# Alternating differential and latent heads, and a gate broadcast inside the head sequence

**Profile.** One profiled execution on the slowest core, in us unless ns is written; L12 is line 12 of the kernel. 1 busy time (PEld: TensorE's weight loads), 2 busy tenths in 40 slices (PEclk: granted clock), 3 DMA queues, 4 the chain that ended last, 5 costly groups with the idle time before them and its releaser, 6 DMA issues.

```text
span 2508.0 us, 32535 instructions
## 1 busy us (share of the span) xinstructions
PE 2384.0 (95%) x12232; PEld 1725.8 (69%) x12232; DVE 923.0 (37%) x2481; ACT 478.7 (19%) x1216; POOL 243.9 (10%) x276
## 2 busy tenths in 40 slices
PE   6999997999999869999999999999999999999993
PEld 3555554676666569999999999999944444444441
DVE  4555555675655432222222222222222222222222
ACT  1121212343333211111111111111111111111112
POOL 0000003010110110000100101010010101000001
PEclk8999997999999979999999999999999999999997
DMA  9222224011110078677777788888899999999984
GB/s 363 83 79 73 72 81 136 1 47 47 31 57 26 33 266 292 224 249 243 254 255 255 258 273 277 269 279 292 293 336 353 352 352 357 360 352 350 358 302 151
DMA packets 276419, 547.52 MB, mean 218 GB/s; under 512 B 11518, under 2 KB 45908, under 8 KB 274364
## 3 DMA queue, kind: packets, MB, share of 16 engines
q1 hardware_dynamic: 261888, 507.48, 57.2%
q0 software_dynamic: 13104, 37.64, 6.3%
q10 hardware_dynamic: 1292, 0.57, 0.1%
HBM read 506.48 MB, written 39.17 MB: 218 GB/s over the span
## 4 chain that ended last, share of the span: by engine, by line
PE 62%; DMA 1%; issue 0%; POOL 0%; DVE 0%; SPq 0%; POOLq 0%; DVEq 0%
PE scores L1262 23%; PE scores L1303 16%; PE bank L1280 11%; PE bank L1323 8%; PE scores L1235 2%; PE bank L1246 1%; PE bank L1294 1%; DMA arena<-in_g_final_dram 0%; DMA x_acc<-arena 0%; POOL arena L1101 0%; DVE arena L1723 0%; DMA arena<-x_hat,arena 0%; SPq L1013 0%; POOLq L838 0%; DVEq L937 0%
## 5 line engine op out<-in xcount | busy, mean ns | idle before, releaser
L1262 PE MATMUL scores<-arena 128*128 128x136 f32 (+10 forms) x4352 | 574.2, 293 | 0.0
L1262 PEld LDWEIGHTS scores<-arena 128*128 128x128 f32 x4352 | 570.8, 196 | 0.0
L1303 PE MATMUL scores<-arena 128*128 128x512 f32 x960 | 420.5, 591 | 0.0
L1303 PEld LDWEIGHTS scores<-arena 128*128 128x128 f32 x960 | 179.1, 189 | 215.9 <-issue 215.9
L1280 PE MATMUL bank<-arena 128*128 128x136 f32 (+10 forms) x2176 | 291.4, 292 | 0.0
L1280 PEld LDWEIGHTS bank<-arena 128*128 128x128 f32 x2176 | 285.1, 189 | 0.0
L1323 PE MATMUL bank<-arena 128*128 128x512 f32 x480 | 213.7, 592 | 0.0
L1688 DVE TENSOR_SCALAR arena<-scores,arena 128x136 f32<-128x136 f32 (+10 forms) x136 | 51.2, 376 | 404.8 <-PE scores L1262 404.8
L486 PE MATMUL scores<-arena 128*128 128x512 f32 (+2 forms) x512 | 185.9, 523 | 3.9 <-ACT arena L553 3.9
L486 PEld LDWEIGHTS scores<-arena 128*128 128x128 f32 x512 | 97.4, 192 | 86.5 <-issue 57.8
L1423 ACT ACTIVATE arena<-arena 128x136 f32<-128x136 f32 (+10 forms) x136 | 45.0, 331 | 583.9 <-DVE arena L1688 583.9
(11 more groups left out here) (266 smaller groups left out, 2253.7 us busy)
## 6 DMA issues: line engine op xcount, KB each, us to landing
arena<-in_w_gate_up_dram SPq DMA_DIRECT2D x128, 2048.0 KB, 8.9
arena<-in_w_down_dram SPq DMA_DIRECT2D x64, 2048.0 KB, 9.0
arena<-in_w_ada_dram SPq DMA_DIRECT2D x33, 512.0 KB, 3.8
arena<-in_b_gate_up_dram SPq DMA_DIRECT2D x15, 1024.0 KB, 10.0
arena<-in_x_dram SPq DMA_DIRECT2D x17, 512.0 KB, 3.8
arena<-in_w_ada_dram SPq DMA_DIRECT2D x4, 2048.0 KB, 18.7
arena<-in_b_down_dram SPq DMA_DIRECT2D x15, 512.0 KB, 12.3
arena<-in_w_in_dram SPq DMA_DIRECT2D x3, 2048.0 KB, 21.5
```

The lines of the kernel that those rows point to most:

```text
L1262: m = pe.matmul(bank[j % 4][:, half * 256:half * 256 + n], w_slot[j // JP][:, k, lo:lo + 255:2], xT[:, k, 0:n], start=(k == 0), stop=(k == ...
L1303: m = pe.matmul(bank[q][:, :], xT[:, k, 0:P], w_slot[q][:, k, :], start=(k == 0), stop=(k == KD - 1))
```

**Starting point.**

- median of three runs: 2516.09 us (2509.99 to 2523.93)
- the profiled execution's own time: 2509.91 us
- its span: 2508.0 us
- TensorE matmul busy (PE): 2384.0 us, 95%
- VectorE busy (DVE): 923.0 us, 37%
- ScalarE busy (ACT): 478.7 us, 19%
- GpSimd busy (POOL): 243.9 us, 10%
- mean granted TensorE clock: 0.965

**Reference program.**

```python
# latent heads
p = jax.nn.softmax(sc, axis=-1);  o_mla = einsum('bhqk,bhkd->bhqd', p, v)
# differential heads: q, k have two halves
p = jax.nn.softmax(sc, axis=-1)
w = p[:, :, 0] - lam * p[:, :, 1]
o_diff = rms_norm(einsum('bhqk,bhkd->bhqd', w, v), g_subln) * (1.0 - lambda_init)
mix = jnp.concatenate([o_mla, o_diff], axis=-1) @ w_out
x = x + gt1 * mix
h = rms_norm(x, g_norm2) * (1.0 + sc2) + sh2
y = moe_ffn(h, ...)          # top 4 of 32 experts
x = rms_norm(x + gt2 * y, g_final)
```

**Modification.** Within a group the units now run as differential head 0, latent 0, differential 1, latent 1, and so on, and after the fourth pair latent 4 to 7. Before, the four differential heads came first. The numbers of items and units follow from the new order, and the steps tied to the last differential head (`sq`, `headnorm`, the early parts of the last tile's output projection) move to later indices. The gate's broadcast becomes two steps of the list, after the units with index 3 and 4 of the first group, each with one bank (bank 7) and one evacuation; the diagonals are written at the first of them.

```diff
+UNITS = (HM, 0, HM + 1, 1, HM + 2, 2, HM + 3, 3, 4, 5, 6, 7)
+ITEMS = [(u, half) for u in UNITS for half in range(1 if u < HM else 2)]
 def item(s, u):
-    return 16 * s + (2 * HD + u if u < HM else 2 * (u - HM))
+    return len(ITEMS) * s + ITEMS.index((u, 0))
 def unit_number(s, u):
-    return (HM + HD) * s + (HD + u if u < HM else u - HM)
+    return len(UNITS) * s + UNITS.index(u)
 def attention_plan():
-    units = [(s, u) for s in range(NS) for u in (*range(HM, HM + HD), *range(HM))]
+    units = [(s, u) for s in range(NS) for u in UNITS]
     ...
-    second = (..., (10, "rank"), (11, "slots"))
-    early = ((7, "oTd"), (8, "mixd0"), (9, "mixd1"), (9, "oTm"), (11, "mixm0"), (11, "mixm1"))
-    heads = ((HD + 1, "sq", 0), (HD + 2, "headnorm", 0), (HD + 3, "sq", 1), (HD + 4, "headnorm", 1))
+    second = (..., (10, "rank"), (10, "slots"))
+    early = ((8, "oTm"), (9, "mixm0"), (9, "mixm1"), (10, "oTd"), (11, "mixd0"), (11, "mixd1"))
+    heads = ((8, "sq", 0), (9, "headnorm", 0), (9, "sq", 1), (10, "headnorm", 1))
     ...
+        if n in (3, 4):
+            put("gate", n - 3, 0)
 # GpSimd
-                pool.wait_ge(s_gt1ev, 2)
+                pool.wait_ge(s_m7ev, misc_of["gate", 1] + 1)
 # TensorE
-                pe.wait_ge(s_gt1, 1 + KD)
-                for h in range(2):
-                    m = pe.matmul(bank[6 + h][:, :], ones, o_sb[:, 0, 0, h * 512:(h + 1) * 512], start=True, stop=True)
-                m.then_inc(s_gt1T, 1)
-                pe.wait_ge(s_gt1ev, 2)
+                    elif kind == "gate":
+                        pe.wait_ge(s_gt1, 1 + KD)
+                        b = misc(misc_of[kind, i])
+                        pe.matmul(b[:, :], ones, o_sb[:, 1, 0, i * 512:(i + 1) * 512], start=True, stop=True).then_inc(s_m7, 1)
 # VectorE
-                for k in range(KD):
-                    v.tensor_scalar(o_sb[:, 0, 0, k * P:(k + 1) * P], ident, mods[:, 16 + k:17 + k], None, ALU.mult).then_inc(s_gt1, 1)
-                v.wait_ge(s_gt1T, 1)
-                for h in range(2):
-                    v.tensor_copy(xh[:, h * 512:(h + 1) * 512], bank[6 + h][:, :]).then_inc(s_gt1ev, 1)
-                v.wait_ge(s_gt1ev, 2)
+                    elif kind == "gate":
+                        if i == 0:
+                            for k in range(KD):
+                                v.tensor_scalar(o_sb[:, 1, 0, k * P:(k + 1) * P], ident, mods[:, 16 + k:17 + k], None,
+                                                ALU.mult).then_inc(s_gt1, 1)
+                        v.wait_ge(s_m7, misc_of[kind, i] + 1)
+                        v.tensor_copy(xh[:, i * 512:(i + 1) * 512], bank[7][:, :]).then_inc(s_m7ev, 1)
```

More of the change, by code:

```diff
@@ L110, in turned @@
     return (2, 3) if kind == "oT" and i == NT - 1 else tuple(range(KD))
+UNITS = (HM, 0, HM + 1, 1, HM + 2, 2, HM + 3, 3, 4, 5, 6, 7)
+ITEMS = [(u, half) for u in UNITS for half in range(1 if u < HM else 2)]
 def item(s, u):
-    return 16 * s + (2 * HD + u if u < HM else 2 * (u - HM))
+    return len(ITEMS) * s + ITEMS.index((u, 0))
 def unit_number(s, u):
-    return (HM + HD) * s + (HD + u if u < HM else u - HM)
+    return len(UNITS) * s + UNITS.index(u)
 def unit_of(n):
-    s, r = divmod(n, 16)
-    return s, (r - 2 * HD if r >= 2 * HD else HM + r // 2)
+    s, r = divmod(n, len(ITEMS))
+    return s, ITEMS[r][0]
 def attention_plan():
-    units = [(s, u) for s in range(NS) for u in (*range(HM, HM + HD), *range(HM))]
+    units = [(s, u) for s in range(NS) for u in UNITS]
     alone = ((1, "oT"), (3, "mix0"), (4, "mix1"), (6, "norm"), (7, "xT"), (8, "router"), (9, "rank"), (11, "slots"))
     first = ((1, "oT"), (2, "mix0"), (3, "mix1"), (4, "norm"), (5, "xT"), (6, "router"), (7, "rank"), (8, "slots"))
-    second = ((4, "oT"), (5, "mix0"), (6, "mix1"), (7, "norm"), (8, "xT"), (9, "router"), (10, "rank"), (11, "slots"))
-    early = ((7, "oTd"), (8, "mixd0"), (9, "mixd1"), (9, "oTm"), (11, "mixm0"), (11, "mixm1"))
-    heads = ((HD + 1, "sq", 0), (HD + 2, "headnorm", 0), (HD + 3, "sq", 1), (HD + 4, "headnorm", 1))
+    second = ((4, "oT"), (5, "mix0"), (6, "mix1"), (7, "norm"), (8, "xT"), (9, "router"), (10, "rank"), (10, "slots"))
+    early = ((8, "oTm"), (9, "mixm0"), (9, "mixm1"), (10, "oTd"), (11, "mixd0"), (11, "mixd1"))
+    heads = ((8, "sq", 0), (9, "headnorm", 0), (9, "sq", 1), (10, "headnorm", 1))
     scored = 0
@@ L840, in hybrid_block @@
         misc_of = {(kind, i): n for n, (kind, i) in enumerate(
-            (kind, i) for kind, i, u, g in steps if kind in (*MIXES, "router", "rank"))}
+            (kind, i) for kind, i, u, g in steps if kind in ("gate", *MIXES, "router", "rank"))}
         var_of = {(kind, i): n for n, (kind, i) in enumerate((kind, i) for kind, i, u, g in steps if kind in ("sq", "mix1"))}
@@ L1183, in _ @@
                     elif kind == "oTm":
-                        pe.wait_ge(s_oev, (HM + HD) * super_of(i) + HD + 4)
+                        pe.wait_ge(s_oev, (HM + HD) * super_of(i) + UNITS.index(3) + 1)
                         turn(o_of(i), g0, turned(kind, i))
@@ L1340, in _ @@
                 m.then_inc(s_gt1T, 1)
-                pe.wait_ge(s_gt1ev, 4)
+                pe.wait_ge(s_gt1ev, 2)
                 pe.wait_ge(s_gx, gathered(0))
@@ L1538, in _ @@
                     elif kind == "sq":
-                        v.wait_ge(s_oev, (HM + HD) * super_of(i) + HD)
+                        v.wait_ge(s_oev, (HM + HD) * super_of(i) + UNITS.index(HM + HD - 1) + 1)
                         od = o_of(i)[:, HM * DV_M:D].rearrange("p (h n) -> p h n", h=HD)
@@ L1570, in _ @@
                         if kind == "mix0" and i == NT - 1:
+                            v.wait_ge(s_m7ev, misc_of["mixd1", i] + 1)
+                        elif kind[:4] == "mixd":
                             v.wait_ge(s_m7ev, misc_of["mixm1", i] + 1)
-                        elif kind[:4] == "mixm":
-                            v.wait_ge(s_m7ev, misc_of["mixd1", i] + 1)
                         v.tensor_tensor(xb[:, i % 2, cut], bank[7][:, :], xb[:, i % 2, cut], ALU.add).then_inc(s_m7ev, 1)
@@ L1644, in _ @@
                                     ALU.mult).then_inc(s_gt1, 1)
-                v.wait_ge(s_gt1T, 2)
+                v.wait_ge(s_gt1T, 1)
                 for h in range(2):
@@ L1648, in _ @@
                 v.memset(yT, 0.0)
-                v.wait_ge(s_gt1ev, 4)
+                v.wait_ge(s_gt1ev, 2)
                 v.wait_ge(s_be, 16)
```

**Effect.** Slower: a run takes 0.88% more time than it did.

| | before | changed |
|---|---|---|
| median of 20 runs | 2516.49 us (2504.88 to 2528.14) | 2549.08 us (2516.09 to 2563.67) |
| ratio, 95% interval | | 1.0088 [1.0067, 1.0110] |
| profiled execution, its span | 2509.91, 2508.0 us | 2551.10, 2549.4 us |
| mean granted TensorE clock | 0.965 | 0.955 |

The kernel became slower by 0.9%. The ratio leaves out the seven runs of the changed kernel with the lowest clocks (0.950 to 0.954), so it is smaller than the ratio of the medians (1.013). The changed kernel's runs spread over 48 us, those of before over 23 us; its fastest run had a mean clock of 0.970, its slowest 0.950.

The account below looks back on a forecast made before the run. TensorE was taken to end last nearly everywhere in the attention stage, the only stage affected. Gains of 10 + 5 + 2 = 17 us were to bring 2516 to 2499 us, range 2483 to 2514.

Parts of the forecast that it names:

- alternating covers waits of TensorE, 10 us: Attention stage: cheap latent heads between dear differential heads cover 10 of TensorE's 25 us idle time.
- filled gaps give the clock back, 5 us: Attention stage: TensorE's clock falls with idling (0.72, later 0.94 and 0.93), so filling the gaps gains another 5 us.
- the gate's move nets 2 us: First group: scores start some 5 us earlier unless query loads hold them; the two steps cost perhaps 3 us later.
- GpSimd's scaling moves and is not saved: Scaling of the output weights, beside which one mix took 2.80 us, moves with the gate; no gain counted.
- The way to the other side: In-order queues put mixes before latent reductions: TensorE waits 20 times 1.5 us, 17 us not won, about 2546; slower 0.08.

**Why the prediction was wrong.**

**The main cause.** TensorE's clock falls at the border between two groups of the attention stage, while the last heads of the one are still running, and stays at the lower of its two levels, 1.2 GHz, for 26 to 38 us with no idle time in between; such a stretch is called a spell here. In the profiled executions attention grew by 40.5 us, 14.0 us of it in the first group, which is treated next. The second group grew by 10.0 us. The fourth grew from 106.0 to 119.6 us at a clock of 0.84 instead of 0.95; in a run of the new head order with the old gate broadcast, whose clock held at 1.00, the same group took 102.5 us. One spell of 38 us therefore costs 17 us. How often spells come depends on more than the order. With the alternating order and the old gate broadcast, four of ten runs took 2534 to 2544 us (clock 0.957 to 0.961) and six took 2506 to 2511 us. With that order in the last four groups only, nine of ten took 2529 to 2542 us, and one 2504.91 us at 0.973. In the changed kernel, which also has the gate steps in the first group, 18 of 20 runs took over 2535 us.

**The second cause.** The gate steps among the first group's heads. That group took 44.2 us before, 47.8 us with the new order alone, 58.2 us with both. With the gate steps moved behind its tenth and eleventh head it took 41.1 us, yet the whole kernel still took 2541.67 us; the run of it that was profiled (2550.83 us) had spells in three later groups. That is why the spells are named first.

**That alternating covers waits of TensorE, 10 us.** Right in kind, wrong in size. The weight loads' waits for the mix fell from 13.0 to 2.5 us. Those for the exponentials fell from 11.1 to 0.7 us on the differential heads' scores, but 3.4 us of them now stand on the latent heads' scores. TensorE's idle time within the five groups fell only from 23.3 to 20.2 us (the sum of length less busy in the windows), 3 us where 10 were counted; with the new order alone it was 20.1 us. The last group gained none: 3.4 us before, 5.6 us after. The error was to price the gain from waits of the weight loads, which overlap running matmuls. Before, these waits were 24.1 us; the matmuls themselves waited 13.3 us for the same two things, and still 7.5 us with the new order alone.

**That filled gaps give the clock back, 5 us.** This is the step that failed. It took the clock to follow idle time. In the run of the new order alone whose clock held, it came true: the third and fourth groups ran at 1.00 and not 0.94 and 0.95, with 5.2 us less of busy time. But the changed kernel's fourth group had less idle time than before (2.8 and 4.7 us) and a lower clock. A stretch of 38.0 us with 38.0 us of busy TensorE ran at 0.51. The Trainium skill's page "TensorE: Matmul & The Clock Gate" (Part 1, The HAM clock gate) says that activity releases the throttle; the trace does not agree for this stretch, at least as the records show activity, and the measurement decides. The same part warns that the clock's trace events can be unreliable and that long stuck spells were seen; here the durations agree with the records, since work that took 4.7 us in a run at a clock of 1.00 took 8.9 us in a spell at 0.50.

**That the gate's move nets 2 us.** The prediction counted 5 us for an earlier start of the scores, unless the query loads held them. They did: the scores wait 10.09 us for the query loads and start 1.2 us earlier. The later cost was put at 3 us. Against the new order alone the first group is 10.4 us longer. Of this only 1.2 us are idle time of TensorE, although it waits 3.33 us for the gate's diagonals; 9.2 us are longer busy time (42.23 and 51.39 us, for 145 and 148 matmul records), at 0.57 and not 0.64. That the clock is behind it shows in a run with 12 matmuls that nothing reads in the wait for the queries: the group took 47.1 us at 0.78 and not 58.2 us at 0.57.

**That GpSimd's scaling moves and is not saved.** Right: a mix of 2.80 us stands beside it before and after, against 0.75 us for a mix apart from it. The Trainium skill's page "SBUF — State Buffer" (section SBUF: two separate sides) describes a port pair that VectorE's operations with two SBUF inputs and GpSimd share; this trace agrees with it (2.80 and 0.75 us).

**The way to the other side.** It was priced at 2546 us, near the 2549 us measured, but by another mechanism: TensorE waiting 1.5 us at each of 20 alternations. Those waits did not come: in the profiled run the matmuls' waits for the mix were 1.7 us in all, against 6.2 us before. The closeness of the number is luck. The right rival was a clock that stays low, and the trace before had shown that it could: 0.72 over the first 50 us, and two dips later.

**What stays open.** What starts a spell. TensorE did the same matmuls with the same waits in the 12 us ahead of a place where one trace shows a spell and another none. The 70 runs of the kernel before, taken with these, lie within 25 us (2503.23 to 2528.14), and its one trace has no spell of this length. With only the gate steps added to it, the old order ran the fourth group at 0.88 in 113.8 us, with 18 us on end at 0.53; so the old order is not proof against spells. Three dense matmuls ahead of the router's small ones, once per group, took one of two spells away and 11 us off the median, where the order alternated in the last four groups only. That the changed kernel's spread of 48 us is a different mix of groups with and without spells is likely, since the clock falls with the time (0.970 to 0.950), but each kernel has only one trace.

**What to carry to other kernels.**

Where TensorE is busy 95% of a stage, an order that covers its waits can gain only the idle time of its matmul side. Here that was 23.3 us in five groups, of which 3 were won, and one stretch of 38 us at the lower clock cost 17. Compare the granted clock of the same group of steps before and after, before looking for a new wait: the same work at 4.7 and at 8.9 us, without a gap on TensorE in either, needs no other explanation. Small single steps such as a broadcast are better put where their engine queues are slack (behind the first group's tenth and eleventh head here, which took 17 us off that group, though only 7 us off the median, too few to be clear of noise), and an in-order GpSimd list must be read too: a long scaling ahead of a 1 us power made VectorE wait 13.02 us.

**What the hardware showed that was not expected.**

- TensorE's clock stayed at the lower level through 38 us without an idle gap in its records (0.51), and the groups in which it does so cost 17 to 18 us more with the same instructions (119.6 and 102.5 us; 135.4 and 117.4 us).
- The fall does not follow from TensorE's work just ahead alone: 12 us of the same matmuls and waits stand ahead of six score matmul records that took 1.99 us in one kernel's trace and 3.43 us in another's.
- Whether this happens differs between runs of one program: 2504.91 us at 0.973 and 2541.69 us at 0.958.
- Added work made a stage faster: 12 matmuls of 128x128 in a wait took the first group from 58.2 to 47.1 us, and four times three of 128x512 at the groups' ends took 11 us off the median of the kernel with the new order in its last four groups.
